# Weight loads of the attention branches in four transfers of 512 columns instead of one of 2048

### What does this kernel compute?

```python
u = rms_norm(h, norm_g[l])
z = u @ w_in[l]                                  # 2048 -> 10752
aq, ak, av, ag, bq, bk, bv, bg, gm = jnp.split(z, offsets, axis=-1)
# A: 8 heads, two softmax maps per head, ALiBi bias, difference of the maps
s = jnp.einsum('bhmqd,bhmkd->bhmqk', qi, k) * scale
s = s - slopes * jnp.abs(pi[:, None] - pos[None, :])
p = jax.nn.softmax(s, axis=-1)
w = p[:, :, 0] - lam * p[:, :, 1]
oa = einsum('bhqk,bhkd->bhqd', w, v)
oa = rms_norm(oa, a_subln_g[l]) * (1.0 - lam_init) * silu(ag)
# B: 8 heads on 2 key heads, rms-normed and rotated q and k
p = softmax(einsum('bkgqd,bksd->bkgqs', rope(rms_norm(bq)), rope(rms_norm(bk))) * scale)
ob = einsum('bkgqs,bksd->bkgqd', p, bv) * silu(bg)
ga, gb = jnp.split(jax.nn.sigmoid(gm), N_BRANCHES, axis=-1)
h = h + (ga * (oa @ w_proj_a[l]) + gb * (ob @ w_proj_b[l])) @ w_out[l]
return rms_norm(h, final_g)
```

### What does the change do?

For the chunks 4 to 51 of `WORDER`, 48 in all, the load is issued as four transfers of 512 columns each. The first four chunks, and the chunks of the gates and the branch projections, are issued as one transfer as before. All four transfers raise the slot's semaphore; the projection waits for the value after the last one.

```diff
@@ -1211,7 +1211,11 @@
                 src = win_d[CHUNK[key[0]] + key[2]]
             else:
                 src = win_d[CHUNK[key[0]] + key[1]]
-            eng.dma_start(out=WR[:, slot * 2048:(slot + 1) * 2048], in_=src).then_inc(*up("dw%d" % slot, key, 16))
+            parts = 4 if NW <= i < N_RING else 1
+            n = 2048 // parts
+            for j in range(parts):
+                eng.dma_start(out=WR[:, slot * 2048 + j * n:slot * 2048 + (j + 1) * n], in_=src[:, j * n:(j + 1) * n]).then_inc(
+                    *up("dw%d" % slot, key if j == parts - 1 else (key, j), 16))
 
         def positions(dst, src, sem, key):
             for r0 in (0, 32):
```

### What does the profiler show before the change?

One profiled execution on the slowest core, in us unless ns is written; L12 is line 12 of the kernel. 1 busy time (PEld: TensorE's weight loads), 2 busy tenths in 40 slices (PEclk: granted clock), 3 DMA queues, 4 the chain that ended last, 5 costly groups with the idle time before them and its releaser, 6 DMA issues.

```text
span 2350.6 us, 36138 instructions; the slowest of 8 cores (2316.1 to 2350.6 us)
## 1 busy us (share of the span) xinstructions
PE 2222.0 (95%) x11721; PEld 1137.3 (48%) x11952; DVE 1226.2 (52%) x2150; ACT 1220.9 (52%) x2380; POOL 103.8 (4%) x178
## 2 busy tenths in 40 slices
PE   4898979999999999999999988999999999998998
PEld 2454545555555555555555544444444444443443
DVE  4776757777777789756676653122122122121433
ACT  5686858787787888777778864111111111111322
POOL 3000000000000000000000000000000100000000
PEclk9999989999999999999999999999999999999999
DMA  8658585775757666998799987444444644448372
GB/s 235 162 95 110 88 101 89 124 113 99 119 95 119 100 115 104 156 151 154 140 157 169 166 142 130 72 72 81 81 81 71 109 72 81 81 88 208 100 244 105
DMA packets 585046, 280.84 MB, mean 119 GB/s; under 512 B 558064, under 2 KB 558448, under 8 KB 578208
## 3 DMA queue, kind: packets, MB, share of 16 engines
q1 hardware_dynamic: 562016, 192.19, 42.1%
q0 software_dynamic: 22848, 86.32, 23.0%
HBM read 208.54 MB, written 16.78 MB: 96 GB/s over the span
## 4 chain that ended last, share of the span: by engine, by line
PE 79%; DMA 9%; DVE 6%; issue 4%; ACT 1%; DVEq 0%; SPq 0%; ACTq 0%; another core or an unknown queue 0%
PE psB L591 23%; PE psA L722 9%; PE psB L722 9%; PE psB L624 8%; PE psA L652 7%; DMA wt<-p 5%; PE psA L740 5%; PE psB L740 5%; PE psA L771 4%; PE psA L674 4%; PE psB L771 4%; DMA p<-x 2%; DMA wt<-x 1%; DVE psB L1102 1%; ACT p L824 1%
## 5 line engine op out<-in xcount | busy, mean ns | idle before, releaser
L591 PE MATMUL psB<-u,wr 128*128 128x512 bf16 x3235 | 820.8, 381 | 15.6 <-DVE qx L1108 8.6
L824 ACT ACTIVATE p<-psA 128x1024 bf16<-128x1024 f32 x512 | 525.2, 1026 | 192.2 <-PE psA L652 101.0
L591 PEld LDWEIGHTS psB<-u,wr 128*128 128x128 bf16 x3328 | 320.8, 98 | 361.8 <-issue 22.1
L824 ACT ACTIVATE p<-psA,ssq 128x1024 bf16<-128x1024 f32 x256 | 284.9, 1113 | 121.8 <-PE psA L674 105.3
L652 PE MATMUL psA<-kx,qx 96*128 96x512 bf16 (+7 forms) x1190 | 309.6, 347 | 17.7 <-ACT p L824 15.1
L722 PE MATMUL psB<-u,wr 128*128 128x512 bf16 x1004 | 225.0, 379 | 3.8 <-DVE p L1066 2.8
L722 PE MATMUL psA<-u,wr 128*128 128x512 bf16 x1005 | 225.2, 379 | 1.0
L652 PEld LDWEIGHTS psA<-kx,qx 96*128 96x128 bf16 (+1 forms) x1216 | 118.6, 98 | 133.2 <-issue 22.3
L1018 DVE TENSOR_TENSOR p<-p 128x2048 bf16<-128x2048 bf16 x128 | 156.8, 1225 | 14.0 <-DVE p L1016 0.9
L722 PEld LDWEIGHTS psB<-u,wr 128*128 128x128 bf16 x1024 | 100.1, 98 | 123.2 <-issue 2.8
L722 PEld LDWEIGHTS psA<-u,wr 128*128 128x128 bf16 x1024 | 100.2, 98 | 120.6
(11 more groups left out here) (190 smaller groups left out, 2537.2 us busy)
## 6 DMA issues: line engine op xcount, KB each, us to landing
wr<-w_in POOLq DMA_DIRECT2D x116, 512.0 KB, 5.8
wt<-x SPq DMA_DIRECT2D x16, 1024.0 KB, 7.9
wr<-w_proj POOLq DMA_DIRECT2D x32, 512.0 KB, 5.7
u<-x SPq DMA_DIRECT2D x10, 1024.0 KB, 6.6
out<-u SPq DMA_DIRECT2D x9, 1024.0 KB, 8.5
wt<-p SPq DMA_TRANSPOSE x256, 4.4
wr<-x SPq DMA_DIRECT2D x4, 1024.0 KB, 29.0
vr<-w_out POOLq DMA_DIRECT2D x2, 2048.0 KB, 28.6
```

The source lines that it names most:

```text
L591: r = eng.matmul(PS[BANK[x]][:, :], lhsT=w[:, kc, :], rhs=u_tokens(kc, x[2] * BS, BS), start=(kc == 0), stop=(kc == KC - 1))
L824: eng.activation(out=dst[:, half * 1024:(half + 1) * 1024], in_=pair(i), func=AF.Exp, scale=scale, accum_out=asum(T, m, half)).then_inc(*u ...
```

### How long did it take before?

| | before |
|---|---|
| time, median of 3 runs | 2356.39 us (2353.43 to 2364.56) |
| profiled execution, its own time | 2352.18 us |
| span of its slowest core | 2350.6 us (cores 2316.1 to 2350.6) |
| PE busy | 2222.0 us (95%) |
| DVE busy | 1226.2 us (52%) |
| ACT busy | 1220.9 us (52%) |
| POOL busy | 103.8 us (4%) |
| software DMA queue (weights) | 22848 packets, 86.32 MB, 23.0% of 16 engines |
| hardware DMA queue (the rest, with the transposes) | 562016 packets, 192.19 MB, 42.1% of 16 engines |
| `wr<-w_in`, issue to landing | median 5.8 us |
| `wt<-p` transposes, issue to landing | median 4.4 us |

### What was expected?

The prediction took TensorE to bound the attention branches. From 2356 us it took off 7 us, a quarter of 29.3 us of waits, for 2349 us, 8 times in 10 between 2334 and 2362 us.

### Faster or slower?

Run time went down by 0.51%.

The change makes the kernel faster: 2350.45 us median of 20 runs (lowest 2338.11) against 2361.64 us for the kernel before on the same occasions (20 runs, lowest 2353.43). The ratio is 0.9949, 95% interval 0.9935 to 0.9963, so some 12 us. Measured again later it was 0.995 (0.9926 to 0.9974).

A forecast was written before the change was run, and what follows sets the result against it.

The forecast's parts named there:

- the loads are not waited for and hurt the transposes: Attention branches: GpSimd issues weight loads long before use; they can delay probability transposes on the same DMA engines, up to 11.2 us.
- six long pieces of transposes in the chain: Chain pieces of 10.71 to 24.77 us at 188, 299, 411, 518, 616 and 722 us, each beside two GpSimd loads.
- the three further issues per load cost nothing: Three more issues of 0.53 us per load, 76 us on GpSimd, which is idle there: nothing on the path.
- 29.3 us were to be had: Most that can be won: TensorE idle time hanging on transposes, 14.2 us direct waits plus 15.1 us waits for ScalarE.
- a quarter of it would come back: Smaller packets let transposes in sooner, but most of a load still goes first: 29.3 x 0.25 = 7 us won.
- the shorter packets could cost more than they bring: DMA engines, last stretch: 0.3 us more in each of 48 loads, 14 us, giving 2370 us; slower by over 0.5%: 0.12.

### Why was the prediction right in its direction and half right in its size?

**The main cause.** The kernel before loses about 29 us to tangles: stretches in which a 1 MB weight load and the transposes of the probabilities are in process on the same DMA engines and both crawl, so that TensorE waits for a transpose, directly or through ScalarE. With the 48 loads of the attention branches cut to 16 of 2048 columns the ratio to before was 0.9876. Dividing each load makes tangles rarer and shorter, and the change, with four transfers per load, came to 0.9949. It stops at less than half of the 29 us, some 12 us, because each of its transfers reads 2 KB out of every 8 KB of HBM: with the same four column transfers reading whole blocks the ratio was 0.9893, and with the same packets in four transfers of 32 partitions it was 0.9877.

**The time itself: luck in part.** The forecast was 2349 us, from 2356 us less 7 us; the median after was 2350.45 us. The kernel before measured 2361.64 us on the same occasions, though, and the gain by the ratio was 12 us: two errors of 5 us each cancel.

**That the loads are not waited for and hurt the transposes: right.** No load appears among TensorE's waits of the attention branches before. The forecast took six long pieces of transposes in the chain, at 188 to 722 us, for the places of the harm. The first two were, at 188 and 299 us on core 6, where transposes took 7.0 to 11.2 us on their queue. The other four cost less: no transpose there took over 6 us, and TensorE was hardly disturbed at 400 to 420 us, for one. Core 6 before (stretch, busy time of TensorE, its weight loads, VectorE, ScalarE and GpSimd with counts, granted clock, DMA share, GB/s):

```profile
300.00:320.00 20.00, 11.14 (x47) 4.65 (x46) 8.67 (x16) 8.37 (x17) 0.53 (x1) 0.83 1.25 87
400.00:420.00 20.00, 19.89 (x119) 11.19 (x120) 16.25 (x29) 16.15 (x32) 1.22 (x2) 1.00 0.72 129
```

**That the three further issues per load cost nothing: right.** GpSimd's busy time rose from 103.8 to 184.9 us, 81 us against the 76 us that were forecast, and the kernel with four transfers of 32 partitions and small pieces, which has as many issues, runs at 0.9877.

**That 29.3 us were to be had: the size came out by luck, with a term missing.** The forecast took 29.3 us of TensorE's idle time from one core, the slowest of that trace. The run with hardly any load gives 29 us for the kernel. But those were the waits of the worst core; the mean of the same two waits over the cores was 14.7 us, and with hardly any load they were 0. The idle time is not all of it either: after a tangle the granted clock shows the 1.2 GHz level for a while. On core 2 before, the falls took the mean clock of 200 to 220 us to 0.59, and that time was in no term of the sum. Per core the level of 1.2 GHz held for 22.2 us in 150 to 1430 us before and for 13.7 us with hardly any load; at half the clock the difference costs at most some 4 us, an estimate. Mean waits and clock together are near the change of the mean span over the cores in the two profiled executions, 17 us (2337.1 us before, 2319.8 us with hardly any load). The kernel's time gains more than that, because it is the time of the slowest of eight cores, and the tangles fall on the cores unevenly.

**That a quarter of it would come back: mis-sized.** The forecast was a quarter of the 29.3 us, 7 us; measured were 12 us. The reason given for the small share was that a transpose has many more packets than a load, so that most of the load goes first whatever its packets. Two runs contradict it. One transfer of small packets, with the pieces side by side in HBM, gave 0.9938, so packet size counts without further transfers; its stalls are as many (33 late heads of the first branch against 32), but milder. Four transfers of 32 partitions with the packets of before gave 0.9904 and 3 late heads, so the number of transfers counts for more, and the forecast had no term for it. How much of the change's own gain belongs to either is open, since it alters both and the two do not add up.

The Trainium skill, page "DMA: Bandwidth & Descriptors", section "Queues, rings and completion order", says that each engine takes turns between the queues it has work for, and that a turn is a whole packet of about 9 to 17 descriptors in a typical case. By that rule a load of 8 pieces per engine would be one turn, and four transfers would be at least four (an estimate; a descriptor is taken here for one piece, which the profile counts as a packet). The runs agree with it as far as the number of transfers counts. By that rule alone the change and the transfers of 32 partitions with the same packets would fare alike, and they measured 0.9949 and 0.9877. The traces do not show where a turn ends.

**That the shorter packets could cost more than they bring: it did not come about.** The forecast gave this 2370 us, by 0.3 us more in each load. The cost is real and larger: the software queue's time rose from 23.0% to 24.4% of 16 engines, some 33 us over 48 loads, or 0.7 us each. It was not paid: the four transfers of 32 partitions with small pieces have a share of 24.7% and are among the fastest of all. That a transpose which comes a microsecond later has slack is the likely reason; no run shows it by itself. What was paid is another thing: the 2 KB pieces of the change lie 8 KB apart in HBM.

**Where the gain sits.** In the later heads of the second branch it is sure: a stretch of 64 exponentials there took 118.6 us on average before and 113.4 us on every core after. In the first branch it is a matter of chance for each head and core: 32 of 56 heads took over 1 us longer than an undisturbed one before, 18 after, 3 with four transfers of 32 partitions and large packets. As the slowest of eight cores sets the time, a few tangles that are left on one core are enough to keep it. Late in the second branch, at 1340 to 1390 us, the change takes nothing away. It ends with the attention branches' own chunks, and there the loads of the gates have begun, which are whole in every run. With hardly any load in the 48, TensorE still waited 6.9 us per core for ScalarE at the scores of that stretch, as before (6.6 us).

### What carries over to other kernels?

When, as here, a bulk load shares the DMA engines with transfers that the critical path waits for, give the load out in several transfers, even if the load itself has slack and each piece is less efficient; here four transfers of a 1 MB load brought up to 1.2%. Cut it so that every transfer reads long or neighbouring pieces of HBM (by rows, or with the blocks laid out for it), for the cut by columns out of a row-major array gave back half. To see such a case, look for short stretches with a high DMA share and fewer GB/s than their neighbours, on all cores and not on the slowest alone. Get the most that can be won from a run with hardly any load before choosing a remedy. Then look whether the remedy covers every load beside such transfers: here the first loads of the next stage ran among the last transposes and stayed whole. What dividing them would bring was not run.

### What did the hardware show that was not expected?

- A higher DMA share can go with less moved: a share of 1.26 at 111 GB/s in a tangle, 1.03 at 152 GB/s without. In one tangle 174 transpose packets of 256 bytes took over 200 ns each, where the median is 18 ns.
- The same four transfers of 128 pieces of 2 KB ran at 0.995 with the pieces 8 KB apart in HBM and at 0.9893 with the pieces side by side. What in the memory makes this was not tried.
- Smaller transfers were better. The Trainium skill, page "DMA: Bandwidth & Descriptors", section "Bandwidth", advises transfers of 1 MiB or more for at least 75% of peak. In this kernel the loads of 1 MB in four pieces of 256 KB made it faster by up to 1.2%, since what counted here was how long the transposes were held up and not the load's own rate. The load's rate was hardly touched: 4.6 us instead of 4.4 us with four transfers of 32 partitions.
- A stall costs more than its length: on core 6 before, three falls of the granted clock to the 1.2 GHz level, of 6.8 us each, followed the tangles between 190 and 330 us.
- Of the cores, the odd ones have the long loads late in the second branch: 8.6 to 11.5 us at about every second load, where the even ones took 4 to 5.3 us. Why was not tried.
